# Eight reorderings of issue order in the input projection and the convolution stage of a two-block transformer kernel

## Chip, core, metric

The kernel runs on one core of one Trainium2 chip. The metric is the device time of one execution in microseconds (us); before the change it is 1525.25, the median of 3 runs (1524.53 to 1525.26). One more execution was profiled; it took 1524.18 us, and all durations below are from its trace.

## The reference, cut to what matters

One sequence of 256 tokens, width 1024, goes through a first block (a hybrid mixer, cross attention to a memory of 256 rows, a SwiGLU) and a second block (spatial gating with dilated attention, then a product-key expert layer over all 16384 experts). The change lies in the mixer and in the projection of the memory rows:

```python
h = rms_norm(x, norm_mix_g)
u_conv, q, kc, vc, ks, vs, kw, vw, g_heads, g_conv, g_attn = split(h @ w_in)
# conv branch
a, gt = split(u_conv)
v = a * sigmoid(gt)
v = depthwise_conv_31_taps(v) + dw_b
conv_out = silu(layer_norm(v)) @ pw_w
# attention branch (compressed, selected and windowed keys; bias from a table by distance)
nsa_out = nsa_attention(q, kc, vc, ks, vs, kw, vw, g_heads, ...)
y = sigmoid(g_conv) * conv_out + sigmoid(g_attn) * nsa_out
x = x + y @ w_out
...
k, v = split(mem @ xkv_w)      # cross attention's keys and values
```

## The kernel before

The program is written by hand, engine by engine, with semaphores; the order of the lines is the order of execution, and nothing is rescheduled. All activations are kept transposed, 8 chunks (KC) of 128 features by 256 tokens.

**Weights.** All large weights pass as one stream of units, each 128 x 1024 floats (512 KB), through a ring of 4 slots (`ring_raw`). For each unit the scalar engine (ACT) rounds it to a high part (`ring_hi`, `hi`, L1210), the vector engine (DVE) subtracts to get the low part (`ring_lo`, `lo`, L1792), and TensorE (PE) multiplies three times, high by high, high by low and low by high (`three`, L389 to L391; 24 products of 256 columns for a unit in `project_cols`). A unit u can be rounded once unit u-4 was used; its load can start once the low part of u-4 is made. `hi_to(n)` and `lo_to(n)` treat all units up to n that are still due, so where these calls stand in each engine's program sets where the unit's work falls. `STAGES` fixes the order of the units: xk 6, uconv 16, kc, vc, q, ks, kw, gates, v, gattn 8, gconv 8, xkb 2, xv 8, pwout 16 and so on.

**Operands.** An activation is split in the same way, chunk by chunk, into `operand_parts`: `operand` (ACT, L1267) rounds a chunk, `operand_rest` (DVE, L1831) makes the low part, and PE waits for each chunk (`chunk_ready`) in the first unit that uses the operand. `O_MIX` is the normed input, first used by two units that are computed side by side (`project_two`); `O_XV` is the memory rows, read a second time for the last key columns (`xkb`) and for the values (`xv`); `O_CONV` is the convolution's output.

**The opening.** PE projects six units of the memory (xk). Behind the fourth it sums the squares of x (`norm(N_MIX)`, L496), behind the fifth it multiplies the bias table by a one-hot matrix of distances (`brow`, L528). ACT takes the root, DVE the reciprocal and the gain, and the two make `O_MIX` in four steps of two chunks, DVE with one weight unit (`lo_to`) between the first and the second step.

**The attention pairs.** Sixteen heads in 8 pairs; beside each pair PE computes two gate units. DVE carries the pair's bias, scale and weighing, and also the 240 taps of the 31-wide convolution (`some_taps`, L1883), a few at a time. Behind the last pair's taps stands the splitting of the memory rows, `operand_rest(O_XV, ...)`.

**The convolution's end.** PE: unit xkb 0, unit xkb 1, xv 0, the product that sums the convolution over features (`conv_sum`, L673), xv 1, the product that sums the squares (`conv_var`, L678), xv 2, xv 3, xv 4 to 7, then the units of pwout, which need `O_CONV`. An xv unit is a `row_unit`: 12 products of 512 columns (L480 to L482). DVE: the last taps, the feature sum, low parts, centring (L2005), the reciprocal (`rstd`, L1813), a low part, the layer norm's gain in 8 pieces (L2011), low parts of xv 6 and xv 7, the product with the gate (L2016), then the low parts of `O_CONV` (L2022) with weight units between. ACT: the sigmoids of the two gates (L1405, L1407, each over 128 x 2048) with the copies of the xkb banks between (`copy_cols`, L1232), the squares, the root, eight SiLUs (L1420), the copy of the first value rows (L1238), the rounding of xv 7, and then the high parts of `O_CONV`. The four value banks are taken before xv 0, two of them are those that hold the xkb results, so PE waits there for both copies.

## Time and profile before

| | before |
|---|---|
| median of 3 runs | 1525.25 us |
| the profiled execution, whole | 1524.18 us |
| its span | 1522.4 us |
| PE busy | 1507.1 us (99%) |
| PE weight loads busy | 1375.7 us (90%) |
| DVE busy | 1138.5 us (75%) |
| ACT busy | 919.0 us (60%) |
| POOL (GpSimd) busy | 287.5 us (19%) |

A row of a timeline gives the start in us, the duration, the engine, the line, the operation with its output and inputs, and the count of merged instructions; in square brackets stands how long the engine was idle before it and which engine's result ended that. Products of PE overlap in the pipe: one of 256 columns is shown with 0.28 us, while the next starts 0.12 us later; so steps are read from start to start.

### The profile page before, as it was taken

Reading aid. Unit: us, or ns where it says so; the run is one execution under the profiler, and the core shown is the slowest. Engines: PE = TensorE matmul, PEld = TensorE weight load, DVE = VectorE, ACT = ScalarE, POOL = GpSimd, SP = SyncE. Lnnn points to the kernel's source line nnn. Section 1 sums busy time; section 2 is a strip of 40 time slices with the busy share of each in tenths; the row PEclk is TensorE's granted clock in tenths of the full one; section 3 lists DMA queues with packets and bytes.
Section 4 is the critical chain, followed back from the end, with each engine's and each line's share of the span. In section 5 each row is a group of like instructions: output and inputs, shape, how many; then the busy total and the mean of one; then the engine's idle time right before and its main releaser. Section 6 shows DMA issues by size and latency. Waiting matters only on the chain.

```text
span 1522.4 us, 30070 instructions
## 1 busy us (share of the span) xinstructions
PE 1507.1 (99%) x10162; PEld 1375.7 (90%) x10162; DVE 1138.5 (75%) x2396; ACT 919.0 (60%) x1834; POOL 287.5 (19%) x358
## 2 busy tenths in 40 slices
PE   9999998999999999999999999999999999999998
PEld 8998887999999998889999999999998888888886
DVE  5899998764666566878999976888887666666665
ACT  6546787554644446755565566888886555555554
POOL 2011330000100000000000006999994000000000
PEclk9999999999999999999999999999999999999999
DMA  7573433543565554443555555444444555555553
GB/s 245 206 257 111 150 111 135 187 163 123 182 195 180 181 184 150 161 139 112 169 190 180 172 200 167 139 141 149 139 140 164 193 193 193 193 193 193 193 193 110
DMA packets 71151, 257.81 MB, mean 169 GB/s; under 512 B 8305, under 2 KB 8513, under 8 KB 70817
## 3 DMA queue, kind: packets, MB, share of 16 engines
q1 hardware_dynamic: 68112, 246.97, 48.8%
q0 software_dynamic: 2960, 9.86, 2.0%
q8 instruction: 42, 0.69, 0.2%
q14 instruction: 37, 0.30, 0.1%
HBM read 254.67 MB, written 1.08 MB: 168 GB/s over the span
## 4 chain that ended last, share of the span: by engine, by line
PE 91%; DVE 5%; ACT 2%; issue 1%; DMA 0%; POOL 0%; DVEq 0%; SPq 0%; ACTq 0%; POOLq 0%
PE bank L389 14%; PE bank L390 14%; PE bank L391 14%; PE bank L396 8%; PE bank L1052 8%; PE bank L1054 8%; PE bank L1053 8%; PE bank L398 4%; PE bank L1025 4%; PE bank L480 1%; PE bank L482 1%; PE bank L481 1%; DVE ring_lo L1792 1%; DVE arena L1883 1%; PE bank L408 1%; PE bank L496 1%
## 5 line engine op out<-in xcount | busy, mean ns | idle before, releaser
L1792 DVE TENSOR_TENSOR ring_lo<-ring_raw,ring_hi 128x1024 fp32r<-128x1024 f32 x458 | 559.6, 1226 | 201.5 <-ACT ring_hi L1210 198.6
L1210 ACT ACTIVATE ring_hi<-ring_raw 128x1024 fp32r<-128x1024 f32 (+1 forms) x460 | 480.5, 1047 | 73.8 <-PE bank L391 59.7
L389 PE MATMUL bank<-operand_parts,ring_hi 128*128 128x256 f32 x1616 | 464.0, 287 | 5.1 <-DVE operand_parts L1831 3.8
L390 PE MATMUL bank<-operand_parts,ring_hi 128*128 128x256 f32 x1616 | 457.8, 283 | 0.0
L391 PE MATMUL bank<-operand_parts,ring_lo 128*128 128x256 f32 x1616 | 457.7, 283 | 0.0
L389 PEld LDWEIGHTS bank<-operand_parts,ring_hi 128*128 128x128 f32 x1616 | 310.4, 192 | 11.6 <-issue 6.6
L390 PEld LDWEIGHTS bank<-operand_parts,ring_hi 128*128 128x128 f32 x1616 | 310.6, 192 | 0.4
L391 PEld LDWEIGHTS bank<-operand_parts,ring_lo 128*128 128x128 f32 x1616 | 310.5, 192 | 0.0
L1193 POOL TENSOR_SCALAR onehots<-iota_k,routeT 128x128 f32<-128x128 f32 x256 | 226.7, 901 | 206.4 <-ACT routeT L1678 194.2
L1052 PE MATMUL bank<-ring_hi,hidden_hi 128*128 128x512 f32 x512 | 199.4, 389 | 1.5 <-DVE hidden_lo L2465 1.5
L1054 PE MATMUL bank<-ring_hi,hidden_lo 128*128 128x512 f32 x512 | 199.2, 389 | 0.0
L1053 PE MATMUL bank<-ring_lo,hidden_hi 128*128 128x512 f32 x512 | 199.2, 389 | 0.0
L396 PE MATMUL bank<-operand_parts,ring_hi 128*128 128x512 f32 x512 | 186.8, 405 | 0.0
L1688 ACT ACTIVATE hidden_hi<-arena 128x256 fp32r (+1 forms) x128 | 53.5, 418 | 173.0 <-PE bank L1054 171.0
L398 PE MATMUL bank<-operand_parts,ring_lo 128*128 128x256 f32 x512 | 143.0, 279 | 0.0
L2465 DVE TENSOR_TENSOR hidden_lo<-arena,hidden_hi 128x256 fp32r<-128x256 f32 x128 | 54.5, 426 | 85.0 <-ACT hidden_hi L1688 84.6
L1052 PEld LDWEIGHTS bank<-ring_hi,hidden_hi 128*128 128x128 f32 x512 | 96.1, 188 | 22.2 <-DVE hidden_lo L2465 1.5
L1053 PEld LDWEIGHTS bank<-ring_lo,hidden_hi 128*128 128x128 f32 x512 | 96.1, 188 | 20.0
L1054 PEld LDWEIGHTS bank<-ring_hi,hidden_lo 128*128 128x128 f32 x512 | 96.1, 188 | 19.8
L396 PEld LDWEIGHTS bank<-operand_parts,ring_hi 128*128 128x128 f32 x512 | 96.3, 188 | 19.6
L1883 DVE SCALAR_TENSOR_TENSOR arena<-arena 128x256 f32<-128x256 f32 x240 | 104.0, 496 | 0.2
L398 PEld LDWEIGHTS bank<-operand_parts,ring_lo 128*128 128x128 f32 x512 | 96.7, 189 | 0.0
(326 smaller groups left out, 2081.6 us busy)
## 6 DMA issues: line engine op xcount, KB each, us to landing
ring_raw<-in_stream SPq DMA_DIRECT2D x467, 512.0 KB, 3.5
arena<-bias_rows POOLq DMA_DIRECT2D x8, 384.0 KB, 4.9
arena<-in_memT SPq DMA_DIRECT2D x2, 512.0 KB, 4.9
arena<-in_xT POOLq DMA_DIRECT2D x1, 1024.0 KB, 5.6
arena<-in_w POOLq DMA_DIRECT2D x2, 512.0 KB, 10.5
arena<-in_memT POOLq DMA_DIRECT2D x1, 1024.0 KB, 5.3
out_rows<-arena SPq DMA_DIRECT2D x4, 256.0 KB, 2.0
arena<-arena POOLq DMA_DIRECT2D x4, 128.0 KB, 4.6
```

Of the source, the lines that this page charges most:

```text
L389: pe.matmul(out, wh, xh, start=start, stop=False, **kw)
L390: pe.matmul(out, wh, xl, start=False, stop=False, **kw)
L391: return pe.matmul(out, wl, xh, start=False, stop=stop, **kw)
L396: pe.matmul(bank[b][:, :], w_hi[:, slot, c0], a_parts[:, c, :, :].rearrange("p a s -> p (a s)"), start=start, stop=False, skip_group_check ...
L398: return pe.matmul(bank[b][:, 0:S], w_lo[:, slot, c0], a_hi[:, c, :], start=False, stop=stop, skip_group_check=True)
L1052: pe.matmul(o, h_hi[:, par, t0], w_hi[:, slot, n0], start=False, stop=False, skip_group_check=True)
L1053: pe.matmul(o, h_hi[:, par, t0], w_lo[:, slot, n0], start=False, stop=False, skip_group_check=True)
L1054: return pe.matmul(o, h_lo[:, par, t0], w_hi[:, slot, n0], start=False, stop=last, skip_group_check=True)
L1193: ins = pool.tensor_scalar(hot[:, q, j, :], iota_k[:], routeT[:, 1, token], None, ALU.is_equal)
L1210: act.activation(dst, raw[:, slot, 0:n], ACT.Copy).then_inc(hi_ready, 1)
L1792: dve.tensor_tensor(w_lo[:, slot, 0:n], raw[:, slot, 0:n], (raw if n == 1 else w_hi)[:, slot, 0:n].bitcast(F32), ALU.subtract)\
L1883: dve.scalar_tensor_tensor(cacc[:, c, :], vconv[:, c, k:k + S], dw[:, c, k:k + 1], cacc[:, c, :], ALU.mult, ALU.add)\
```

## The change

Eight edits, all of order; no instruction is added or removed.

1. PE, opening: the sum of squares stays behind the fourth xk unit, and the bias table's product follows directly behind it, ahead of the fifth unit instead of behind it.
2. ACT, opening: the dummy root that loads the root's table (`sqrt_ahead`) is moved from behind the fourth copy to behind the third.
3. ACT, `O_MIX`: the weight unit that was rounded behind all eight chunks is rounded behind four.
4. DVE, `O_MIX`: the low part of the same unit is made between the third step of two chunks and the fourth (`c % 4 == 0`), instead of behind the fourth.
5. DVE, last pair: the eight low parts of the memory rows are made behind the first 3 of the last pair's 10 taps.
6. ACT, gates: the copy of xkb 0 goes ahead of the first sigmoid, the copy of xkb 1 (with the weight unit rounded ahead of it) and one more weight unit ahead of the second.
7. PE: the convolution's feature sum goes behind xv 1 (it was behind xv 0).
8. PE: the sum of squares goes behind xv 3 (it was behind xv 1).

Where DVE makes `O_MIX`, the engine's order before was this (L1823 is the gain, L1831 the low part of a chunk, L1792 the low part of a weight unit):

```order
L1823 SCALAR_TENSOR_TENSOR arena<-arena,std 128x256 x2
L1831 TENSOR_TENSOR operand_parts<-arena,operand_parts 128x256 x2
L1792 TENSOR_TENSOR ring_lo<-ring_raw,ring_hi 128x1024
L1823 SCALAR_TENSOR_TENSOR arena<-arena,std 128x256 x2
L1831 TENSOR_TENSOR operand_parts<-arena,operand_parts 128x256 x2
L1823 SCALAR_TENSOR_TENSOR arena<-arena,std 128x256 x2
L1831 TENSOR_TENSOR operand_parts<-arena,operand_parts 128x256 x2
L1823 SCALAR_TENSOR_TENSOR arena<-arena,std 128x256 x2
L1831 TENSOR_TENSOR operand_parts<-arena,operand_parts 128x256 x2
L1792 TENSOR_TENSOR ring_lo<-ring_raw,ring_hi 128x1024 x4
L1872 TENSOR_TENSOR arena<-bank,act_out 128x256
```

and now it is this (the same code stands at L1825, L1833 and L1794):

```order
L1825 SCALAR_TENSOR_TENSOR arena<-arena,std 128x256 x2
L1833 TENSOR_TENSOR operand_parts<-arena,operand_parts 128x256 x2
L1794 TENSOR_TENSOR ring_lo<-ring_raw,ring_hi 128x1024
L1825 SCALAR_TENSOR_TENSOR arena<-arena,std 128x256 x2
L1833 TENSOR_TENSOR operand_parts<-arena,operand_parts 128x256 x2
L1825 SCALAR_TENSOR_TENSOR arena<-arena,std 128x256 x2
L1833 TENSOR_TENSOR operand_parts<-arena,operand_parts 128x256 x2
L1794 TENSOR_TENSOR ring_lo<-ring_raw,ring_hi 128x1024
L1825 SCALAR_TENSOR_TENSOR arena<-arena,std 128x256 x2
L1833 TENSOR_TENSOR operand_parts<-arena,operand_parts 128x256 x2
L1794 TENSOR_TENSOR ring_lo<-ring_raw,ring_hi 128x1024 x3
```

One weight unit has moved from behind the last two chunks to ahead of them.

On DVE in the last pair of heads, the order before was (L1883 are taps, L1831 the memory rows, L1998 the convolution's sum):

```order
L1883 SCALAR_TENSOR_TENSOR arena<-arena 128x256 x4
L1792 TENSOR_TENSOR ring_lo<-ring_raw,ring_hi 128x1024
L1883 SCALAR_TENSOR_TENSOR arena<-arena 128x256 x10
L1831 TENSOR_TENSOR operand_parts<-arena,operand_parts 128x256 x8
L1792 TENSOR_TENSOR ring_lo<-ring_raw,ring_hi 128x1024
L1883 SCALAR_TENSOR_TENSOR arena<-arena 128x256 x7
L1998 TENSOR_TENSOR arena<-arena 128x256
```

and now (the taps are at L1885, the memory rows at L1833, the sum at L2001):

```order
L1794 TENSOR_TENSOR ring_lo<-ring_raw,ring_hi 128x1024
L1885 SCALAR_TENSOR_TENSOR arena<-arena 128x256 x4
L1794 TENSOR_TENSOR ring_lo<-ring_raw,ring_hi 128x1024
L1885 SCALAR_TENSOR_TENSOR arena<-arena 128x256 x3
L1833 TENSOR_TENSOR operand_parts<-arena,operand_parts 128x256 x8
L1885 SCALAR_TENSOR_TENSOR arena<-arena 128x256 x7
L1794 TENSOR_TENSOR ring_lo<-ring_raw,ring_hi 128x1024
L1885 SCALAR_TENSOR_TENSOR arena<-arena 128x256 x7
L2001 TENSOR_TENSOR arena<-arena 128x256
```

The eight memory pieces have moved ahead of 7 taps; everything behind them is as it was.

On ACT behind the last pair (L1232 are the copies of xkb 0 from bank 4 and of xkb 1 from bank 5, L1405 and L1407 the sigmoids, L1210 weight units), the order before was:

```order
L1386 ACTIVATE arena<-bank6 128x256
L1405 ACT_TABLE_LOAD
L1405 ACTIVATE arena<-arena 128x2048
L1232 ACTIVATE arena<-bank4 128x256
L1407 ACTIVATE arena<-arena 128x2048
L1210 ACTIVATE ring_hi<-ring_raw 128x1024
L1232 ACTIVATE arena<-bank5 128x256
L1210 ACTIVATE ring_hi<-ring_raw 128x1024 x2
```

and now (copies at L1231, sigmoids at L1408 and L1411, weight units at L1209):

```order
L1388 ACTIVATE arena<-bank6 128x256
L1231 ACTIVATE arena<-bank4 128x256
L1408 ACT_TABLE_LOAD
L1408 ACTIVATE arena<-arena 128x2048
L1209 ACTIVATE ring_hi<-ring_raw 128x1024
L1231 ACTIVATE arena<-bank5 128x256
L1209 ACTIVATE ring_hi<-ring_raw 128x1024
L1411 ACTIVATE arena<-arena 128x2048
L1209 ACTIVATE ring_hi<-ring_raw 128x1024
```

The first copy now stands ahead of the table load and the first sigmoid, and the second copy ahead of the second sigmoid; the first sigmoid now stands between the two copies.

The diff:

```diff
--- before.py
+++ after.py
@@ -522,13 +522,12 @@
                 else:
                     project_cols(U["xk"] + n, 4 + cj % 4, ("xk", n), O_MEM if n == RAW else None, last=n == 5)
                 cj += 1
-                if n == 4:
+                if n == 3:
+                    pe.wait_ge(init, 2)
+                    norm(N_MIX)
                     pe.wait_ge(onehot_in, 32)
                     take(2, "brow")
                     pe.matmul(bank[2][0:NH, :], relb[0:32], onehot[0:32], start=True, stop=True).then_inc(brow_done, 1)
-                if n == 3:
-                    pe.wait_ge(init, 2)
-                    norm(N_MIX)
 
             for n in range(2):
                 take(4 + (cj + n) % 4, ("uconv", n))
@@ -668,17 +667,17 @@
                 for t in range(TT):
                     take(2 + 2 * half + t, (f"xv{half}", t))
             row_unit(U["xv"], 0, 2)
+            row_unit(U["xv"], 1, 2)
             pe.wait_ge(csum_done, 1)
             drained(0)
             pe.matmul(bank[0][:, 0:S], ones[:], csum, start=True, stop=True).then_inc(conv_sum, 1)
-            row_unit(U["xv"], 1, 2)
+            row_unit(U["xv"], 2, 2)
+            row_unit(U["xv"], 3, 2)
             take(1, "cvar")
             for c in range(KC):
                 pe.wait_ge(conv_sq, c + 1)
                 m = pe.matmul(bank[1][:, 0:S], ones[:], hf[:, c, :], start=c == 0, stop=c == KC - 1)
             m.then_inc(conv_var, 1)
-            row_unit(U["xv"], 2, 2)
-            row_unit(U["xv"], 3, 2)
             for j in range(4):
                 row_unit(U["xv"] + 4, j, 4)
 
@@ -1263,6 +1262,8 @@
                         act.wait_ge(opnd_used, RELEASED[k] + c + 1)
                     else:
                         act.wait_ge(unit_done, FIRST_USE[k])
+                    if k == O_MIX and c == KC // 2:
+                        hi_to(FIRST_USE[k] + RING - 1)
                     ready(c)
                     act.activation(a_hi[:, c, :], source(c), ACT.Copy).then_inc(opnd_hi, 1)
                 hi_to(FIRST_USE[k] + RING - 1)
@@ -1288,12 +1289,13 @@
                     act.wait_ge(x_in, 16)
                     act.activation(sq, xT, ACT.Square).then_inc(norm_sq, 1)
                 copy_cols("xk", j, kx[:, j, :])
+                if j == 2:
+                    act.wait_ge(init, 2)
+                    sqrt_ahead()
                 if j == 4:
                     act.wait_ge(brow_done, 1)
                     act.activation(brow[0:NH, S:2 * S], bank[2][0:NH, 0:S], ACT.Copy, scale=-1.0).then_inc(bank_free[2], 1)
                 if j == 3:
-                    act.wait_ge(init, 2)
-                    sqrt_ahead()
                     norm(N_MIX)
             act.wait_ge(consts_in, 48)
 
@@ -1402,11 +1404,11 @@
             nsa_out(NH // 2 - 1)
             hi_to(U["xkb"] + RING)
             emptied(act, ("gate", 15))
+            copy_cols("xkb", 0, kx[:, 6, :])
             act.activation(gatt, gatt, ACT.Sigmoid).then_inc(gate_sig, 1)
-            copy_cols("xkb", 0, kx[:, 6, :])
-            act.activation(gcon, gcon, ACT.Sigmoid).then_inc(gate_sig, 1)
             copy_cols("xkb", 1, kx[:, 7, :])
             hi_to(U["xv"] + RING)
+            act.activation(gcon, gcon, ACT.Sigmoid).then_inc(gate_sig, 1)
             hi_to(U["xv"] + 1 + RING)
             for c in range(KC):
                 act.wait_ge(conv_cent, c + 1)
@@ -1860,8 +1862,8 @@
             for c in range(0, KC, 2):
                 gained(G_MIX, hf, (c, c + 1))
                 operand_rest(O_MIX, lambda c: hf[:, c, :], (c, c + 1))
-                if c == 0:
-                    lo_to(U["uconv"] + 2)
+                if c % 4 == 0:
+                    lo_to(U["uconv"] + 2 + c // 4)
             dve.wait_ge(init, 3)
             dve.wait_ge(brow_out, 16)
 
@@ -1980,6 +1982,8 @@
                 if pair + 1 < NH // 2:
                     nsa_scale(2 * pair + 2)
                     nsa_weigh(2 * pair + 2)
+                if pair + 1 == NH // 2:
+                    operand_rest(O_XV, lambda c: mem2[:, c, :])
                 some_taps(3)
                 if pair + 1 < NH // 2:
                     nsa_scale(2 * pair + 3)
@@ -1990,7 +1994,6 @@
                     lo_to(U["gattn"] + 2 * pair + 2 + RING)
                 some_taps(4)
 
-            operand_rest(O_XV, lambda c: mem2[:, c, :])
             lo_to(U["xkb"] + RING)
             some_taps(KC * (CONV_W - 1))
             dve.wait_ge(csum_seq, 5)
```

## Rows read from the trace of the kernel before

**Rows 1.** waits of the tensor engine, whole span: engine, line, awaited; total us, times, longest
```profile
PE bank L389 <- DVE operand_parts L1831: 3.8, 1, 3.8
```

**Rows 2.** windows: stretch, length, busy us (count) per engine, granted clock, DMA share, GB/s
```profile
240.00:245.00 5.00, 2.68 (x17) 2.71 (x18) 5.00 (x14) 3.43 (x3) 0.00 (x0) 0.86 0.16 62
245.00:250.00 5.00, 4.79 (x33) 4.58 (x31) 4.33 (x11) 3.21 (x4) 0.00 (x0) 0.80 0.27 105
```

**Rows 3.** timeline, PE, 20 to 40: start, us, engine, line, instruction [idle before]
```profile
34.26 0.38 PE L389 MATMUL bank<-operand_parts,ring_hi 128*128 128x256 f32 x1
...
36.40 0.39 PE L389 MATMUL bank<-operand_parts,ring_hi 128*128 128x256 f32 x1 [0.41 <-DVE ring_lo L1792]
```

**Rows 4.** timeline, DVE, same stretch
```profile
32.76 0.87 DVE L1823 SCALAR_TENSOR_TENSOR arena<-arena,std 128x256 f32<-128x256 f32 x2
33.78 0.82 DVE L1831 TENSOR_TENSOR operand_parts<-arena,operand_parts 128x256 fp32r<-128x256 f32 x2 [0.15 <-ACT operand_parts L1267]
35.12 3.68 DVE L1792 TENSOR_TENSOR ring_lo<-ring_raw,ring_hi 128x1024 fp32r<-128x1024 f32 x3 [0.52 <-ACT ring_hi L1210]
```

**Rows 5.** timeline, ACT, same stretch
```profile
22.74 0.46 ACT L1242 ACTIVATE std<-bank,eps 128x256 f32<-128x256 f32 x1
```

**Rows 6.** timeline, PE, 240 to 280
```profile
242.32 0.36 PE L389 MATMUL bank<-operand_parts,ring_hi 128*128 128x256 f32 x1 [3.83 <-DVE operand_parts L1831]
...
249.39 0.28 PE L390 MATMUL bank<-operand_parts,ring_hi 128*128 128x256 f32 x1
249.51 0.28 PE L391 MATMUL bank<-operand_parts,ring_lo 128*128 128x256 f32 x1
250.46 0.47 PE L480 MATMUL bank<-ring_hi,operand_parts 128*128 128x512 f32 x1 [0.68 <-ACT arena L1232]
...
253.31 0.59 PE L673 MATMUL bank<-arena,ones_mean 128*128 128x256 f32 x2
...
256.51 3.61 PE L678 MATMUL bank<-arena,ones_mean 128*128 128x256 f32 x16
259.77 0.58 PE L480 MATMUL bank<-ring_hi,operand_parts 128*128 128x512 f32 x1
...
276.30 0.28 PE L389 MATMUL bank<-operand_parts,ring_hi 128*128 128x256 f32 x1
...
278.01 0.39 PE L389 MATMUL bank<-operand_parts,ring_hi 128*128 128x256 f32 x1
```

**Rows 7.** timeline, DVE, 235 to 280
```profile
237.79 4.05 DVE L1883 SCALAR_TENSOR_TENSOR arena<-arena 128x256 f32<-128x256 f32 x10
241.75 2.78 DVE L1831 TENSOR_TENSOR operand_parts<-arena,operand_parts 128x256 fp32r<-128x256 f32 x8
...
260.74 1.75 DVE L1813 RECIPROCAL std<-std 128x256 f32<-128x256 f32 x1 [2.92 <-ACT std L1416]
...
263.67 3.25 DVE L2011 SCALAR_TENSOR_TENSOR arena<-arena,std 128x256 f32<-128x256 f32 x8
...
270.58 1.23 DVE L1792 TENSOR_TENSOR ring_lo<-ring_raw,ring_hi 128x1024 fp32r<-128x1024 f32 x1 [2.52 <-ACT ring_hi L1210]
...
277.53 1.43 DVE L2022 TENSOR_TENSOR operand_parts<-arena,operand_parts 128x256 fp32r<-128x256 f32 x4
```

**Rows 8.** timeline, ACT, 240 to 270
```profile
240.25 1.28 ACT L1405 ACT_TABLE_LOAD   x1
241.54 1.92 ACT L1405 ACTIVATE arena<-arena 128x2048 f32<-128x2048 f32 x1
...
247.07 1.91 ACT L1407 ACTIVATE arena<-arena 128x2048 f32<-128x2048 f32 x1
248.87 1.05 ACT L1210 ACTIVATE ring_hi<-ring_raw 128x1024 fp32r<-128x1024 f32 x1
249.82 0.38 ACT L1232 ACTIVATE arena<-bank 128x256 f32<-128x256 f32 x1
...
265.33 3.31 ACT L1420 ACTIVATE arena<-arena 128x256 f32<-128x256 f32 x8
```

## The prediction

> **What bounds the kernel now.** I read the waits of TensorE first. TensorE (PE) is busy for nearly the whole span, so time can only be won where it stands still, runs at its low clock, or is handed its work earlier. Its longest wait of the whole span lies in the part that is changed: 3.8 us for the memory rows' low parts [rows 1]. The windows show the second loss behind it: the granted clock is 0.86 and 0.80 of the full 2.4 GHz in the two stretches after that wait [rows 2], so part of each was run at 1.2 GHz. The timelines of PE, DVE and ACT then show who is late at each place. In the opening PE stood 0.41 us for a weight unit's low part [rows 3]. In the last pair DVE is without a gap (10 taps, then at once 8 memory pieces) [rows 7]. Behind it comes a chain that PE hardly shows as a wait: square sum on PE, root on ACT, reciprocal, gain on DVE, SiLU on ACT, weight unit, split. PE had nominally reached pwout at 276.30, and its fifth chunk, due 12 products of 0.12 us later (277.74), began at 278.01 [rows 6], 0.48 behind the start of the DVE piece that it needs (277.53) [rows 7]. So at the end of this stage PE and that chain are level to 0.3 us, and whoever gets later sets the time.
>
> **Opening (edits 1 to 4).** The bias table's product and the fifth xk unit change places on PE; the sum of both stays, and `O_MIX` starts behind the sixth unit either way: 0. On ACT the dummy root goes ahead of one rounding and one copy which stood ahead of it; the same instructions lie ahead of the real root at 22.74, which follows with no idle time [rows 5], so it starts when it did. DVE's reciprocal may start some 0.4 us later, since the low part ahead of it now waits for a later rounding, but its result is wanted by a chunk that PE frees only in the sixth unit: 0.
> Edits 3 and 4 put one low part ahead of the last two chunks. Three of them took 3.68 us [rows 4], about 1.2 each, 1.15 from start to start. The gain of the last two chunks then starts not at 32.76 but at 33.9, and the pieces not at 33.78 but at 34.9 [rows 4]; PE's chunk, which began at 34.26 with the first piece just done [rows 3], begins at 35.4. PE's next unit began at 36.40 after the wait, where it would have begun at 35.84 without it (36.40 less 0.41 and a start-up of 0.15) [rows 3]. Now that unit is ready in time and the chunks are late: 35.84 + 1.15 = 36.99, against 36.40. Loss 0.6. Bounds: a gain of 0.56 if the chunks are not late, a loss of 1.15 if the old wait stays as well. DVE and ACT keep pace with PE in the next units, so I let it pass through whole. No DMA is moved; the loads of units follow the low parts, and here one follows earlier.
>
> **Last pair (edit 5).** Ten taps take 237.79 to 241.75, 0.396 each [rows 7]. The memory pieces start 7 taps, 2.77 us, earlier, at 238.98, and PE at 242.32 - 2.77 = 239.55. The pieces come every 0.335 us (2.78 for 8 [rows 7], less the overlap), PE uses one every 0.36, so it runs through. The wait of 3.83 falls to 1.06. The taps behind are as much later as the pieces took, and from the next weight unit on DVE stands where it stood.
> The low clock: from 242.32 to 249.51 PE began 47 further products [rows 6], 7.19 us; at 0.12 (the step at 249.39 to 249.51) and 0.07 for the start they take 5.71. So the drop cost 1.48 us. With a wait of 1.06 I take it to be gone. xkb 0 then ends at about 242.45 and xkb 1 at 245.35, 4.25 earlier than before, and this is the largest gain in reach.
>
> **The copies (edit 6).** It is not kept. PE's xv 0 needs both xkb banks emptied. Before, the copy of xkb 1 started at 249.82 and PE at 250.46: 0.64 apart [rows 6, 8]. The first sigmoid lay in PE's wait; now it stands behind the copy of xkb 0 and ahead of that of xkb 1. Copy of xkb 0: PE's last product starts at 242.38, and 0.31 behind that comes the copy (as 249.51 and 249.82), 242.69. Table load 0.40 later, 243.09; sigmoid 1.29 later (240.25 to 241.54), 244.37; weight unit 1.80 later (247.07 to 248.87), 246.17; copy of xkb 1 0.95 later, 247.12; PE 0.64 later, 247.76 [rows 8]. So xv 0 starts 2.70 earlier, not 4.25, and a new PE wait of about 2.1 us stands ahead of it.
> The Trainium skill (ScalarE: Activation LUTs, "What ACT_TABLE_LOAD costs") puts 1.38 us of drain beside the 1.28 of each load. Here the sigmoid starts 1.29 behind its load [rows 8] and no idle time stands ahead of the load, so I do not see the drain. By the rule the copy of xkb 1 and all behind it would be 1.4 later, and the sum below 3.6 instead of 2.2.
>
> **The sums (edits 7 and 8).** Two row units and the feature sum's product took 250.46 to 256.51, 6.05 us [rows 6]. Now the same three take 247.76 to 253.81, and the product is the last of them, at about 253.4 against 253.31 before: unmoved. The square sum started at 256.51; now two more row units of (276.30 - 259.77) / 6 = 2.755 us [rows 6] stand ahead of it: 253.81 + 5.51 = 259.32, or 2.8 later. It was not PE that needed the sums, it is the chain. Reciprocal 4.23 later (256.51 to 260.74), 263.55; gain 2.93 later (260.74 to 263.67), 266.48 [rows 6, 7]. The SiLUs started at 265.33 [rows 8], held by their table load; now they wait for the first gain, 266.48 + 0.45 = 266.93: 1.6 later. DVE's low part of xv 7 had been waiting 2.52 us for ACT, behind the SiLUs, and started at 270.58 [rows 7]; now 272.2. The gate's product, the chunks and the weight units between follow with no slack, so PE's fifth chunk of pwout begins at 278.01 + 1.6 = 279.6. What PE won before that it gives back in waits: about 1 us at xv 5 (its low part stands behind the reciprocal), 1.5 at xv 6 (behind the gain), 1.1 ahead of pwout, 0.7 inside it. Loss 1.6. Bounds: a gain of 2.7 if the chain had slack for all of it, a loss of 2.8 if the SiLUs had been held by the gain already.
>
> **Sum.** 0.6 + 1.6 = 2.2 us more, 1526.4 on the profiled execution's 1524.18. That execution lies 1.07 under the median of the runs; on the median, 1525.25 + 2.2 = 1527.4. The range of the case itself, by half of each bound, is 1526 to 1529. What a measurement of this kernel can tell from no change is 0.2%, 3.05 us, so this case counts as no change.
>
> **Rivals.**
> (a) *The gain is kept.* The copies cost nothing and the chain is not tight: -4.25 + 0.6 = -3.65, 1521.6. For it: the two losses it removes are plain in [rows 1, 2]. Against it: the steps of rows 8 in the new order, and the 0.48 us between DVE's piece and PE's chunk. 12%.
> (b) *Half kept.* The sigmoid holds PE but the chain has slack: -2.7 + 0.6 = -2.1, 1523.2. It needs PE, not DVE, to be late at pwout; the 2.52 us that DVE idled [rows 7] speak for it, but they ended with ACT, which is in the chain. 12%.
> (c) *The clock falls again, slower.* There are now five waits of 0.7 to 2.1 us between 238 and 280 where there was one long one. The trace shows a fall behind 3.83 us of idle time and none behind 0.68 [rows 6]; 2.1 lies between. If it falls once in xv 0 or xv 1, the feature sum and the whole chain move by the 1.48 worked out above; likewise in pwout: 2.2 + 1.5 = 3.7, 1528.9. It decides from the wait ahead of xv 0: if xkb 1's copy is not late, it cannot happen there. 20%.
> (d) *The drain of the table loads*, as a cost of ACT that shows only when it has just been at work: 3.6, 1528.8. Rows 8 speak against it. 3%.
> (e) *The opening gains*, with the chunks not late: -0.56 + 1.6 = +1.0, 1526.3. It counts as no change. 8%.
> My own case has 45%.
>
> **Chances and range.** Faster by over 0.2%: (a), 12%, and a little of (b): 14%. Slower: (c) and (d) 23%, and the upper edge of my own case: 27%. The rest is the same, 59%. The range takes in (a)'s edge and (c): 1521.8 to 1529.9.
>
> **What would show it.** Right: PE's wait for memory pieces near 1.1 us; no clock below 1.00 in 240 to 250; PE's wait ahead of xv 0 (released by ACT's copy) near 2.1; the square sum's first product some 2.8 later than 256.51 plus the opening's shift of 0.6; new waits of PE for low parts at xv 5 and xv 6; PE's chunk at 34.26 later by 1.15 and no wait for a low part behind it. Wrong: pwout starting at or ahead of 276.3, or a low clock anywhere in 245 to 285.

## The result and the profile after

The changed kernel takes 1528.04 us (median of 19 runs, 1526.30 to 1528.68), the kernel before 1524.66 (19 runs, 1524.04 to 1526.47). The ratio is 1.0019, with a 95% interval of 1.0012 to 1.0026: slower by 2.9 us (1.8 to 4.0). It is not the quotient of the two medians, which lie 3.4 us apart. The profiled execution took 1527.90 us with a span of 1526.1, against 1524.18 and 1522.4 before, so 3.7 more.

The 19 times fall in two groups with nothing between 1526.83 and 1527.90: 7 runs with a median of 1526.47 and 12 with 1528.21. The mean granted clock is 1.000 in all of the first and 0.998 or 0.999 in all of the second. The profiled run is of the second; of the first there is no profile.

The waits of TensorE (PE) in the changed kernel; columns as in [rows 1]:

```profile
PE bank L480 <- ACT arena L1231: 2.3, 1, 2.3
PE bank L480 <- DVE ring_lo L1794: 2.2, 2, 1.3
PE bank L389 <- DVE operand_parts L1833: 2.2, 2, 1.2
...
PE bank L389 <- DVE ring_lo L1794: 1.3, 3, 0.9
```

The one wait of 3.8 us in [rows 1] has become many of 0.4 to 2.3: the memory rows' wait is now within the third row (1.05 of its 2.2, the rest is the opening's). Two rows name low parts of weight units; at xv 5, at xv 6 and ahead of pwout, where most of this stands, the kernel before has no such wait.

The windows around the new longest wait:

```profile
240.00:245.00 5.00, 4.73 (x39) 4.76 (x40) 5.00 (x15) 2.46 (x4) 0.00 (x0) 1.00 0.24 94
245.00:250.00 5.00, 2.70 (x15) 2.25 (x14) 4.86 (x11) 4.99 (x6) 0.00 (x0) 0.82 0.33 105
250.00:255.00 5.00, 5.00 (x20) 4.09 (x19) 2.41 (x3) 2.10 (x2) 0.00 (x0) 0.84 0.50 163
```

The low clock has gone from 240 to 245, where [rows 2] had 0.86, but it has come back one stage later: 0.82 and 0.84, around the start of xv 0. Each profile has one such place and the clock is 1.00 in the rest of the span.

PE's timeline, the starts that answer to [rows 3] and [rows 6]:

```profile
29.82 0.36 PE L389 MATMUL bank<-operand_parts,ring_hi 128*128 128x256 f32 x1 [0.29 <-DVE ring_lo L1794]
...
35.65 0.39 PE L389 MATMUL bank<-operand_parts,ring_hi 128*128 128x256 f32 x1 [1.16 <-DVE operand_parts L1833]
...
37.22 0.28 PE L389 MATMUL bank<-operand_parts,ring_hi 128*128 128x256 f32 x1
...
240.27 0.35 PE L389 MATMUL bank<-operand_parts,ring_hi 128*128 128x256 f32 x1 [1.05 <-DVE operand_parts L1833]
...
248.55 0.77 PE L480 MATMUL bank<-ring_hi,operand_parts 128*128 128x512 f32 x1 [2.30 <-ACT arena L1231]
...
255.52 0.59 PE L673 MATMUL bank<-arena,ones_mean 128*128 128x256 f32 x2
...
261.44 3.61 PE L679 MATMUL bank<-arena,ones_mean 128*128 128x256 f32 x16
...
268.74 0.50 PE L480 MATMUL bank<-ring_hi,operand_parts 128*128 128x512 f32 x1 [0.95 <-DVE ring_lo L1794]
...
281.79 0.39 PE L389 MATMUL bank<-operand_parts,ring_hi 128*128 128x256 f32 x1 [0.44 <-DVE operand_parts L2025]
```

xv 0 starts at 248.55, behind a wait of 2.30. From there to the feature sum (L673, at 255.52) it takes 6.97 us, part of it at 1.2 GHz. The square sum comes at 261.44, 4.9 later than the 256.51 of [rows 6]. pwout's fifth chunk starts at 281.79, behind a wait for DVE's low part of it, against 278.01: 3.78 later, which is the 3.7 of the whole span.

DVE's timeline, the rows that answer to [rows 7]:

```profile
265.67 1.75 DVE L1815 RECIPROCAL std<-std 128x256 f32<-128x256 f32 x1 [5.64 <-ACT std L1418]
...
268.60 3.25 DVE L2014 SCALAR_TENSOR_TENSOR arena<-arena,std 128x256 f32<-128x256 f32 x8
...
274.36 1.23 DVE L1794 TENSOR_TENSOR ring_lo<-ring_raw,ring_hi 128x1024 fp32r<-128x1024 f32 x1 [1.38 <-ACT ring_hi L1209]
```

The reciprocal starts 4.23 behind the square sum and the gain 2.93 behind that, the steps of before; only the sum they start from is later.

ACT's timeline, the rows that answer to [rows 8]:

```profile
243.47 0.39 ACT L1231 ACTIVATE arena<-bank 128x256 f32<-128x256 f32 x1 [2.52 <-PE bank L391]
243.87 1.28 ACT L1408 ACT_TABLE_LOAD   x1
245.17 1.92 ACT L1408 ACTIVATE arena<-arena 128x2048 f32<-128x2048 f32 x1
...
247.93 0.36 ACT L1231 ACTIVATE arena<-bank 128x256 f32<-128x256 f32 x1
...
269.11 3.31 ACT L1422 ACTIVATE arena<-arena 128x256 f32<-128x256 f32 x8 [1.29 <-DVE arena L2014]
```

The table load (243.87) and the sigmoid (245.17) lie between the two copies (243.47 and 247.93), which are 4.46 us apart. And the SiLUs at 269.11 now show 1.29 us of idle time that ended with DVE's gain; in [rows 8] they stood directly behind their table load.

### The profile page after: what moved, and what is told of

It reads as the page before. It is cut to its first block, busy times and chain, and to the rows that moved or that the text cites. A ratio compares the mean times of both kernels' runs of the same rounds, so it can differ in the third digit from the quotient of the medians.

```text
span 1526.1 us, 30070 instructions
## 1 busy us (share of the span) xinstructions
PE 1508.1 (99%) x10162; PEld 1375.2 (90%) x10162; DVE 1138.0 (75%) x2396; ACT 918.9 (60%) x1834; POOL 287.9 (19%) x358
## 4 chain that ended last, share of the span: by engine, by line
PE 92%; DVE 5%; ACT 2%; issue 1%; DMA 0%; POOL 0%; DVEq 0%; SPq 0%; ACTq 0%; POOLq 0%
PE bank L389 14%; PE bank L390 14%; PE bank L391 14%; PE bank L396 8%; PE bank L1051 8%; PE bank L1052 8%; PE bank L1053 8%; PE bank L398 4%; PE bank L1024 4%; PE bank L480 2%; PE bank L481 1%; PE bank L482 1%; DVE ring_lo L1794 1%; PE bank L408 1%; PE bank L496 1%
## 5 line engine op out<-in xcount | busy, mean ns | idle before, releaser
L1794 DVE TENSOR_TENSOR ring_lo<-ring_raw,ring_hi 128x1024 fp32r<-128x1024 f32 x458 | 559.3, 1226 | 202.3 <-ACT ring_hi L1209 200.0
L1209 ACT ACTIVATE ring_hi<-ring_raw 128x1024 fp32r<-128x1024 f32 (+1 forms) x460 | 480.6, 1047 | 71.8 <-PE bank L391 61.2
L1885 DVE SCALAR_TENSOR_TENSOR arena<-arena 128x256 f32<-128x256 f32 x240 | 104.0, 494 | 0.2
```

Of the source, the lines that this page charges most:

```text
L1209: act.activation(dst, raw[:, slot, 0:n], ACT.Copy).then_inc(hi_ready, 1)
L1794: dve.tensor_tensor(w_lo[:, slot, 0:n], raw[:, slot, 0:n], (raw if n == 1 else w_hi)[:, slot, 0:n].bitcast(F32), ALU.subtract)\
L1885: dve.scalar_tensor_tensor(cacc[:, c, :], vconv[:, c, k:k + S], dw[:, c, k:k + 1], cacc[:, c, :], ALU.mult, ALU.add)\
```

## The experiments

Each time is a median of 11 runs (8 in experiment 4, 10 for the second kernel of experiment 9). Timeline rows are read as in the table's section ahead: start, duration, engine, line. "Before" is the kernel before on the same chip: 1524.82 us for experiments 1, 3, 8 and the second kernel of 9, 1524.63 for 4, 7, 10 and the first kernel of 9, 1524.59 for 2, 5 and 6. All only change the order, but for experiment 10, which adds products whose result nobody reads. In the cuts of code, text in angle brackets and `...` stand for lines that are left out.

**1. The opening alone.** Edits 1 to 4 on the kernel before.

```diff
-                if n == 4:
+                if n == 3:
+                    pe.wait_ge(init, 2)
+                    norm(N_MIX)
                     <the table's product>
...
+                if j == 2:
+                    act.wait_ge(init, 2)
+                    sqrt_ahead()
...
+                    if k == O_MIX and c == KC // 2:
+                        hi_to(FIRST_USE[k] + RING - 1)
...
-                if c == 0:
-                    lo_to(U["uconv"] + 2)
+                if c % 4 == 0:
+                    lo_to(U["uconv"] + 2 + c // 4)
```

> The kernel before with edits 1 to 4 alone (table product, dummy root, one weight unit between chunks on ACT and DVE). My account: the last two chunks of the normed input come 1.15 us later, the old 0.56 us wait behind them is gone, so +0.6 to +0.8 us, a ratio of 1.0004 to 1.0005, and the clock still falls once behind the 3.8 us wait for the memory rows. Rival (the opening gains): -0.5 us. Rival (the opening carries most of the loss of the whole change): +2 us or more.

Measured: 1525.01 us, ratio 1.0004 (0.9995 to 1.0013). The time alone can't tell 0.6 us from nothing; the trace can:

```profile
29.66 0.36 PE L389 MATMUL bank<-operand_parts,ring_hi 128*128 128x256 f32 x1 [0.29 <-DVE ring_lo L1794]
...
35.47 0.39 PE L389 MATMUL bank<-operand_parts,ring_hi 128*128 128x256 f32 x1 [1.17 <-DVE operand_parts L1833]
```

and, of the kernel before, the norm's sums and the same start:

```profile
18.91 3.62 PE L496 MATMUL bank<-arena,ones_mean 128*128 128x256 f32 x16
...
29.57 0.35 PE L389 MATMUL bank<-operand_parts,ring_hi 128*128 128x256 f32 x1 [0.15 <-issue]
```

The chunk is 5.81 behind `O_MIX`'s start (29.66 to 35.47), against 34.26 [rows 3] less 29.57 = 4.69 before: 1.12 later, and the old wait behind it is gone. With the 0.56 that it saves, the opening costs some 0.6 to 0.7 us, so it doesn't carry most of the loss; the time by itself excludes only more than 2.0 us.

**2. The two halves of the opening.** Edits 1 and 2 alone, and edits 3 and 4 alone.

> The kernel before with edits 1 and 2 alone (table product behind the norm's sums, dummy root one copy earlier). My account: nothing to a loss of 0.2 us, ratio 1.0000 to 1.0002. Rival (these carry the opening's loss): +0.6 us.

> The kernel before with edits 3 and 4 alone (the weight unit between the third and the fourth step of two chunks). My account: PE's chunk 1.15 us later, the next unit without a wait, +0.6 us, ratio 1.0004. Rival: 0, edits 1 and 2 carry the loss.

Measured: 1524.76 us, ratio 1.0001 (0.9992 to 1.0010), and 1524.82, ratio 1.0004 (0.9995 to 1.0013). The intervals overlap, and the times decide nothing. PE's timeline in the first kernel:

```profile
18.94 3.62 PE L496 MATMUL bank<-arena,ones_mean 128*128 128x256 f32 x16
...
29.76 0.36 PE L389 MATMUL bank<-operand_parts,ring_hi 128*128 128x256 f32 x1 [0.29 <-DVE ring_lo L1792]
```

`O_MIX` starts 10.82 behind the norm's sums (L496), where it was 29.57 - 18.91 = 10.66 before. So edits 1 and 2 cost 0.16, which I had at 0. ACT's timeline says where from: the fifth unit now ends later on PE, so its copy and that of the table (26.63 and 26.91) stand directly ahead of the first high part of `O_MIX`, which starts 8.24 behind the norm's sums (27.18), where it was 8.03 (26.94). Behind it come the low parts on DVE, for which PE waits. That is edit 1; the dummy root of edit 2 lies ahead of an idle time of ACT of 1.96 us. The chunk (34.45) is 4.69 behind `O_MIX`'s start, as before. In the second kernel:

```profile
29.51 0.36 PE L389 MATMUL bank<-operand_parts,ring_hi 128*128 128x256 f32 x1
...
35.32 0.39 PE L389 MATMUL bank<-operand_parts,ring_hi 128*128 128x256 f32 x1 [1.16 <-DVE operand_parts L1833]
```

Here the chunk is 5.81 behind, as with all four edits. The 1.12 belongs to edits 3 and 4 alone.

**3. The memory rows alone.** Edit 5 on the kernel before.

```diff
+                if pair + 1 == NH // 2:
+                    operand_rest(O_XV, lambda c: mem2[:, c, :])
                 some_taps(3)
...
-            operand_rest(O_XV, lambda c: mem2[:, c, :])
             lo_to(U["xkb"] + RING)
```

> The kernel before with edit 5 alone: memory rows split ahead of the last pair's last 7 taps; sigmoids, copies and sums as before. My account: PE's wait for the memory pieces falls from 3.8 to about 1.1 us; the first sigmoid lies ahead of the first copy and holds nothing that PE needs, the second sigmoid holds the copy of xkb 1 to about 246.6, so xv 0 starts near 247.3 (3.2 us earlier). The sums follow PE at once, so the chain of the convolution moves with it, until the feature sum (DVE's, at 249.4) is ready: total -2.5 to -3.2 us. Rival (the chain hangs on DVE's taps, not on the place of the sums): 0 to -0.5 us.

Measured: 1520.68 us (1520.58 to 1521.62), ratio 0.9976 (0.9967 to 0.9985): 4.1 us less on the medians. One of the eight edits by itself makes the kernel faster than before by more than all eight make it slower.

PE's timeline:

```profile
239.50 0.36 PE L389 MATMUL bank<-operand_parts,ring_hi 128*128 128x256 f32 x1 [1.05 <-DVE operand_parts L1831]
...
246.96 0.47 PE L480 MATMUL bank<-ring_hi,operand_parts 128*128 128x512 f32 x1 [1.48 <-ACT arena L1232]
...
253.01 3.61 PE L678 MATMUL bank<-arena,ones_mean 128*128 128x256 f32 x16
```

The wait is 1.05, and xv 0 and the square sum start 3.5 us earlier than in [rows 6]. The two sigmoids, in ACT's timeline:

```profile
241.51 1.92 ACT L1405 ACTIVATE arena<-arena 128x2048 f32<-128x2048 f32 x1
...
243.59 1.91 ACT L1407 ACTIVATE arena<-arena 128x2048 f32<-128x2048 f32 x1
```

The first starts where it did [rows 8], now beside xkb 0; the second starts 3.5 earlier. The granted clock is 1.00 all through the span but its last 10 us; one window:

```profile
245.00:250.00 5.00, 3.52 (x18) 2.82 (x17) 4.86 (x11) 2.66 (x4) 0.00 (x0) 1.00 0.35 105
```

The rival, that the chain hangs on DVE's taps, is out. I expected 0.9 too little: the second sigmoid starts earlier than I had it, and the span fell by 3.5; the medians by 4.1. Likely other executions of the kernel before lose more to the clock than the profiled one did: three more kernels with the wait of 3.8 do (see experiment 7).

**4. The sums alone.** Edits 7 and 8 on the kernel before.

```diff
             row_unit(U["xv"], 0, 2)
+            row_unit(U["xv"], 1, 2)
             <feature sum>
-            row_unit(U["xv"], 1, 2)
+            row_unit(U["xv"], 2, 2)
+            row_unit(U["xv"], 3, 2)
             <square sum>
-            row_unit(U["xv"], 2, 2)
-            row_unit(U["xv"], 3, 2)
```

> The kernel before with edits 7 and 8 alone (feature sum behind xv 1, square sum behind xv 3). My account: PE reaches xv 0 as before, the square sum starts 5.5 us later, the SiLUs 4.2 us or more later (they had 1.2 us of slack behind their table load), so PE waits at xv 5, xv 6 and pwout and the kernel is 4 to 4.6 us slower, ratio near 1.003. Rival (the sums' place is free, the loss of the whole change comes from the copies, the clock and the opening): 0 to +1 us.

Measured: 1529.06 us, ratio 1.0029 (1.0018 to 1.0040): 4.4 slower. PE's timeline:

```profile
251.39 0.47 PE L480 MATMUL bank<-ring_hi,operand_parts 128*128 128x512 f32 x1 [0.84 <-ACT arena L1232]
...
262.83 3.61 PE L680 MATMUL bank<-arena,ones_mean 128*128 128x256 f32 x16
...
274.43 0.50 PE L480 MATMUL bank<-ring_hi,operand_parts 128*128 128x512 f32 x1 [1.28 <-DVE ring_lo L1792]
```

The square sum starts 11.4 behind xv 0 (251.39 to 262.83), where it was 6.05, and PE later stands 1.28 for xv 6's low part, as the changed kernel does (1.3 in its waits). The rival (their place is free) is out.

**5. The memory rows with the late sums.** Edits 5, 7 and 8.

> The kernel before with edit 5 and edits 7 and 8: memory rows earlier, sums later, copies and opening as before. My account: xv 0 starts at 246.96 as in the kernel with edit 5 alone, the square sum 5.5 us later than there, the SiLUs 4.8 us later: +4.5 us against that kernel, +0.4 against the kernel before. Rival (the late sums only hurt together with the late copies): no more than 1 us slower than edit 5 alone.

Measured: 1525.09 us, ratio 1.0004 (0.9995 to 1.0013), so 4.4 more than with edit 5 alone. The price of the late sums is the same 4.4 whether PE is ahead or not: the chain they hold is what sets the time, in both. (Against the kernel before of its own chip each, it is 4.6.)

**6. The square sum one unit later.** On the kernel of experiment 9 (below), the square sum behind xv 2.

> The fastest kernel so far (edit 5, first sigmoid, both copies, second sigmoid, sums as before), with the square sum behind xv 2 instead of xv 1. My account: the chain ahead of the SiLUs has 1.1 us of slack and pwout's fifth chunk 0 to 0.3 more, so 2.75 us later costs 2.75 - 1.1 = 1.6 us. Rival (one unit is free, only two hurt): 0.

Measured: 1521.99 us, ratio 0.9984 (0.9975 to 0.9993), 1.44 more than without. In PE's timeline the square sum starts

```profile
255.48 3.61 PE L679 MATMUL bank<-arena,ones_mean 128*128 128x256 f32 x16
```

2.80 later than the 252.68 of experiment 9. In ACT's timeline the SiLUs

```profile
263.15 3.31 ACT L1420 ACTIVATE arena<-arena 128x256 f32<-128x256 f32 x8 [1.29 <-DVE arena L2012]
```

start 1.63 later than there (261.52), and so does pwout's fifth chunk (274.20 to 275.84). So 1.17 of the 2.80 was free. It lay behind two table loads: the root, which had started directly behind its load (256.96), starts only 2.17 later (259.13), and the SiLUs, which had also started directly behind theirs, only 1.63. I had expected 1.1 of slack and 1.6 us. With 1.2 free, the 5.4 later of experiments 4 and 5 should cost 4.2, and it cost 4.4.

**7. The copies alone.** Edit 6 on the kernel before.

```diff
+            copy_cols("xkb", 0, kx[:, 6, :])
             act.activation(gatt, gatt, ACT.Sigmoid)
-            copy_cols("xkb", 0, kx[:, 6, :])
-            act.activation(gcon, gcon, ACT.Sigmoid)
             copy_cols("xkb", 1, kx[:, 7, :])
             hi_to(U["xv"] + RING)
+            act.activation(gcon, gcon, ACT.Sigmoid)
```

> The kernel before with edit 6 alone (copy of xkb 0 ahead of the first sigmoid, copy of xkb 1 and a weight unit ahead of the second). My account: the table load and the first sigmoid now run between the two copies and no longer in PE's wait for the memory rows; xv 0 starts near 251.9 instead of 250.46: +1.4 us. Rival (the copies win by going ahead of the sigmoids): -0.5 us or less.

Measured: 1527.46 us, ratio 1.0018 (1.0009 to 1.0027): 2.8 slower, twice what I expected.

ACT's timeline:

```profile
248.93 0.38 ACT L1232 ACTIVATE arena<-bank 128x256 f32<-128x256 f32 x1 [7.64 <-PE bank L391]
249.33 1.28 ACT L1406 ACT_TABLE_LOAD   x1
250.62 1.91 ACT L1406 ACTIVATE arena<-arena 128x2048 f32<-128x2048 f32 x1
```

ACT now idles 7.64 us through PE's wait and does its table load and sigmoid behind it. PE's timeline:

```profile
243.37 0.55 PE L389 MATMUL bank<-operand_parts,ring_hi 128*128 128x256 f32 x1 [3.83 <-DVE operand_parts L1831]
...
251.76 0.28 PE L391 MATMUL bank<-operand_parts,ring_lo 128*128 128x256 f32 x1
254.00 0.47 PE L480 MATMUL bank<-ring_hi,operand_parts 128*128 128x512 f32 x1 [1.96 <-ACT arena L1232]
```

and a window of it:

```profile
245.00:250.00 5.00, 5.00 (x27) 5.00 (x27) 4.89 (x11) 1.06 (x2) 0.00 (x0) 0.55 0.29 105
```

xv 0 starts 3.54 later than in [rows 6]. Of that, 1.05 stood there already when the memory rows' wait ended (243.37 against 242.32), ahead of anything the edit touches; 1.28 is the longer wait ahead of xv 0 (1.96 against 0.68), the expected part; and 1.2 lies in xkb's 48 products (8.39 us from 243.37 to 251.76, against 7.19), in which the clock was low for longer (over 240 to 250 it is 0.66, against 0.83 before). The copies aren't needed for that: in the trace of experiment 1, which leaves them alone, the same 48 products take 8.41 us (243.59 to 252.00) and the clock of 240 to 250 is 0.66 too; in that of experiment 4 they take 8.01 (242.26 to 250.27). So 1.28 is the copies' price in this trace. Why the median is 2.8 over the kernel before's, no run here decides; the sign is settled, the size above 1.3 is not.

**8. The sums back in the changed kernel.** Edits 7 and 8 undone, all else changed.

> The changed kernel with edits 7 and 8 undone: sums behind xv 0 and xv 1 as before, all else changed. My account: the square sum starts some 5.5 us earlier than in the changed kernel, the chain ends some 4 to 5 us earlier, and PE is the bound at pwout again: against the changed kernel -4 us where its clock has fallen and -3 where not, that is -1 us against the kernel before (opening +0.7, PE -2.7, and +1.5 if the clock still falls behind the wait for the copies). Rival (the loss comes from the wait for the copies and the clock, not from the sums): no gain over the changed kernel, +2 to +3.5 against before.

Measured: 1523.94 us, ratio 0.9996 (0.9987 to 1.0005), 4.1 less than the changed kernel's 1528.04. As expected, and still 3.3 above edit 5 alone: the opening and the copies are still there, and with the wait of 2.30 ahead of xv 0 (249.18) the fall of the clock:

```profile
250.00:255.00 5.00, 5.00 (x18) 3.97 (x17) 3.77 (x7) 2.82 (x3) 0.00 (x0) 0.71 0.35 108
```

**9. Another order of the copies, and the fastest kernel.** First the changed kernel with the first sigmoid ahead of both copies and the second behind both:

```diff
+            act.activation(gatt, gatt, ACT.Sigmoid)
             copy_cols("xkb", 0, kx[:, 6, :])
-            act.activation(gatt, gatt, ACT.Sigmoid)
             copy_cols("xkb", 1, kx[:, 7, :])
             hi_to(U["xv"] + RING)
             act.activation(gcon, gcon, ACT.Sigmoid)
```

> The changed kernel, but the first sigmoid ahead of the copy of xkb 0 again and the second behind the copy of xkb 1. My account: PE's wait ahead of xv 0 falls from 2.3 to 0.7 us, the clock never falls, and the chain starts 1.6 + 1.4 us earlier: -3 us against the changed kernel's profile, -1.5 against its undisturbed runs, near +0.5 us against the kernel before. Rival (the chain, not PE's wait, sets the place of the sums): no gain.

Measured: 1525.10 us (1524.72 to 1525.47), ratio 1.0001 (0.9992 to 1.0010), 2.9 less than the changed kernel. PE's timeline:

```profile
240.44 0.36 PE L389 MATMUL bank<-operand_parts,ring_hi 128*128 128x256 f32 x1 [1.06 <-DVE operand_parts L1833]
...
247.19 0.47 PE L480 MATMUL bank<-ring_hi,operand_parts 128*128 128x512 f32 x1 [0.77 <-ACT arena L1231]
...
252.74 0.59 PE L673 MATMUL bank<-arena,ones_mean 128*128 128x256 f32 x2
```

The wait ahead of xv 0 is 0.77, the feature sum is 5.55 behind xv 0 (6.97 in the changed kernel), and there is one group of times only.

Then the same order of copies with edit 5, on the kernel before:

> The kernel before with edit 5 and another order of the copies: first sigmoid, copy of xkb 0, copy of xkb 1, second sigmoid behind both; sums as before, opening as before. My account: xv 0 starts near 246.3 (4.1 us earlier than before), the clock does not fall, the feature sum waits some tenths for DVE: -3.5 to -4.1 us, ratio near 0.9975, the fastest of all. Rival (the chain's end is held by ACT, on which the second sigmoid is now later): -2 us or less.

Measured: 1520.55 us (1520.32 to 1520.86), ratio 0.9972 (0.9963 to 0.9982): 4.3 us faster than before, the fastest run. Over edit 5 alone it wins 0.13 us, less than can be told apart. PE's timeline says why so little:

```profile
246.11 0.47 PE L480 MATMUL bank<-ring_hi,operand_parts 128*128 128x512 f32 x1 [0.68 <-ACT arena L1232]
...
249.38 0.70 PE L673 MATMUL bank<-arena,ones_mean 128*128 128x256 f32 x2 [0.27 <-DVE arena L2000]
...
252.68 3.62 PE L678 MATMUL bank<-arena,ones_mean 128*128 128x256 f32 x16
```

xv 0 starts 0.85 earlier than in experiment 3, but the feature sum waits 0.27 for DVE and the square sum gains only 0.33. So the next bound on xv 0's side is DVE, which has the taps and the feature sum to finish.

**10. PE kept at work in its wait.** The changed kernel, with 8 products that nobody reads ahead of xv 0.

```diff
+            drained(7)
+            for n in range(8):
+                pe.matmul(bank[7][:, 0:P], ones[:], ones[:], start=True, stop=True)
             for half in range(2): <take the four value banks>
```

> The changed kernel with 8 products of 128 columns, whose result nobody reads, on PE in its wait ahead of xv 0. They keep PE at work and lengthen nothing if they end inside the 2.3 us. My account: the clock does not fall in xv 0, all runs fall in the faster of the changed kernel's two groups, near 1526.4, that is -1.5 us on the median. Rival (the two groups of times have another cause than the low clock behind this wait): both groups stay, median unchanged.

Measured: 1526.44 us (1526.40 to 1526.83, 11 runs), ratio 1.0011 (1.0002 to 1.0020).

PE's timeline:

```profile
245.99 1.95 PE L668 MATMUL bank<-ones_mean 128*128 128x128 f32 x16
248.45 0.47 PE L480 MATMUL bank<-ring_hi,operand_parts 128*128 128x512 f32 x1 [0.51 <-ACT arena L1234]
```

and the window:

```profile
245.00:250.00 5.00, 4.49 (x33) 4.06 (x32) 4.86 (x12) 4.99 (x6) 0.00 (x0) 1.00 0.36 105
```

The filler takes 1.95 us (two passes for each product), PE's wait is down to 0.51, xv 0 starts as late as ever (248.45), and the clock stays at 1.00. The upper group of times is gone: all 11 runs lie with the changed kernel's seven. So the gap between the groups is the fall of the clock around xv 0, which is also the only one in the profile of the upper group.

## Why the prediction was right, step by step

Forecast: 1527.4, range 1521.8 to 1529.9, my own case +2.2. Measured: +2.9 (1.8 to 4.0), 1528.04 on the median, 3.4 over that of the kernel before. The steps of the order (rows, copies, sums, the late chunk of the opening) were right in place and nearly in size. The forecast's sum left out the clock, though, and "a low clock anywhere in 245 to 285" was my own sign of being wrong: it came. What happened in most runs is my case with rival (c)'s 1.5 us on top. In the profile the loss adds up as 0.7 for the opening, 0.1 from ahead of it, 1.4 for the clock and 1.6 for the sums, 3.8. That the total still lies near 2.2 is in part luck: 7 of 19 runs were spared the fall.

- *Last pair.* Wait forecast at 1.06, measured 1.05. The clock at 1.00 behind it: right.
- *Copies.* Forecast xv 0 at 247.76 and a wait of about 2.1. Measured 248.55; the opening had brought 0.7 and the run had 0.1 from ahead of it, so 247.75 by my count; wait 2.30. Right, and experiments 7 and 9 show that the table load and the sigmoid between the copies are the cause.
- *Sums.* Forecast: SiLUs held by the gain instead of by their table, DVE's xv 7 part 1.6 later, and PE waits of 1, 1.5, 1.1 and 0.7. Measured: 274.36 - 270.58 = 3.8, less 0.8 for the start and the opening and 1.4 for the clock: 1.6. The waits are 0.95, 1.3, 0.9 and 0.44 as the profile counts idle time. Right. I took the chain as tight at pwout, and experiments 4 to 6 show it: 5.4 us later costs 4.4, 2.8 later costs 1.44.
- *Opening.* Forecast 0.6 with nothing for edits 1 and 2; measured 37.22 - 36.40 = 0.82. `O_MIX` starts 0.25 later than before (29.82 against 29.57), 0.16 of it by edits 1 and 2 (experiment 2) and 0.1 from ahead of them, so the opening costs 0.7. The term that was mis-sized is edits 1 and 2, at 0. I had followed PE's order and the root, and not ACT's two copies, which now stand directly ahead of `O_MIX`'s first high part (experiment 2). The root didn't start when it did either: it came 4.46 behind the norm's sums (23.47 less 19.01), where it was 3.83. That cost nothing, as DVE then still stood idle 0.54 for ACT.
- *The clock.* This is the step that failed in its weight. I held "no low clock" likelier than rival (c), at 45% and 20%, because the trace of before had a fall behind 3.83 us idle and none behind 0.68. It fell around the wait of 2.30, by the groups of times in 12 of 19 runs. The price was right: 1.48 forecast; 1.42 from the traces (6.97 from xv 0 to the feature sum against 5.55 in the kernel of experiment 9 with the late sums), 1.74 between the groups' medians. The 7 undisturbed runs lie 1.8 above the kernel before, near my own case, the 12 others 3.6 above it, near (c)'s 3.7.

Rivals (a) and (b) asked for more slack in the chain than the 1.2 us that experiment 6 shows. (e) asked for chunks that are not late, and they are late by 1.12. (d), the drain of a table load of which the Trainium skill speaks (ScalarE: Activation LUTs, "What ACT_TABLE_LOAD costs"), did not show: the sigmoid starts 1.30 behind the start of its load in the changed kernel (243.87 to 245.17) and 1.29 in experiment 7 (249.33 to 250.62).

The account of the whole, in medians: edit 5 gives -4.1; the late sums +4.4 (experiment 5 over 3); that is experiment 5's 1525.09; the opening's 0.7 and what the free order of copies saves (xv 0 is 6.75 behind the first xkb product in experiment 9, 247.19 - 240.44, and 7.46 in experiment 3, 246.96 - 239.50) cancel to within 0.1, which gives 1525.10; the sigmoid between the copies +1.3 (1526.44 over 1525.10); the clock +1.6 on the median (1528.04 over 1526.44). The kernel before differs by 0.2 us between the chips of these runs, so the terms hold to a few tenths.

## What to carry to other kernels

An edit that lets the busiest engine run ahead can win nothing if, in the same breath, a small step of that engine's program that starts a long chain elsewhere is put behind the work it has run ahead into: move the wait, leave the chain's start where it is in time. Before moving work out of an engine's queue position, ask whose wait it had been hiding in; here a sigmoid that was free in one wait cost 1.3 us in the next. And try such edits singly: here the other seven, in the groups in which they were tried, each cost time or brought none, and edit 5 alone gave 4.1 us.

## What the runs showed of the hardware that I had not expected

The fall of TensorE's clock at a wait is not the same in each execution of one program. With an idle time of 2.30 us the profiles of the changed kernel and of experiment 8 both show it, but by the times it came in only 12 of 19 runs of the changed kernel. With one of 0.51 (the filler), of 1.48 (edit 5 alone), of 1.56 (experiment 5) and of 1.96 (experiment 7, ahead of xv 0) the profile shows none there.

Behind the same 3.8 us of idle time its length differs. The 48 products of xkb, whose order is the same in all, take 7.19 us in the kernel before and 7.20 with edits 3 and 4 alone, 7.98 with edits 1 and 2 alone, 8.01 in experiment 4, 8.39 in experiment 7 and 8.41 in experiment 1. The granted clock of 240 to 250 is 0.83 in the first two and 0.66 in the four others. So one profile of this kernel can be 1.2 us off in this place alone, and a difference of that size between two profiles is not the edit's.

The spread of the times goes with it only in part. The runs of the kernel before spread over 2.4 us (1524.04 to 1526.47), the two narrowest spreads are those of kernels with little idle time here, 0.54 us in the fastest kernel of experiment 9 (0.68 idle) and 0.43 in experiment 10 (0.51); but experiment 6, with 0.77 idle, spreads over 1.6 (1521.85 to 1523.46).
